# A post-norm hybrid encoder layer on 8 cores: the last tile's merge and down projections taken in two halves of 256 tokens

**Profiler page.** The page is one execution under the profiler, slowest core; times in us unless marked ns, Lnnn a source line. Parts: engine busy times, 40 slices in busy tenths (PEclk is TensorE's granted clock), DMA queues, the critical chain, the costliest instruction groups (busy, mean ns, idle before and its releaser), DMA issues.

```text
span 2649.6 us, 38856 instructions; the slowest of 8 cores (2616.7 to 2649.6 us)
## 1 busy us (share of the span) xinstructions
PE 2434.6 (92%) x13410; PEld 1245.9 (47%) x13666; DVE 1726.0 (65%) x3043; ACT 1582.4 (60%) x2354; POOL 219.1 (8%) x563
## 2 busy tenths in 40 slices
PE   6988899889889989989999999999999999998797
PEld 3544444434445444454455544454444544454343
DVE  4757764748647577564875768756776658655654
ACT  5856774538645478462775657765686648742452
POOL 2111211001210011000010001100010001100010
PEclk9989999999999999999999999999999999999898
DMA  9999687789886757855444554455445454435353
GB/s 183 193 193 183 112 151 127 184 208 186 187 165 178 220 142 195 187 165 180 150 144 135 187 186 131 140 159 165 165 150 152 159 183 142 136 111 172 106 161 120
DMA packets 119710, 430.20 MB, mean 162 GB/s; under 512 B 13280, under 2 KB 13408, under 8 KB 119520
## 3 DMA queue, kind: packets, MB, share of 16 engines
q1 hardware_dynamic: 90576, 326.23, 37.2%
q0 software_dynamic: 28944, 101.46, 24.6%
HBM read 469.84 MB, written 59.24 MB: 200 GB/s over the span
## 4 chain that ended last, share of the span: by engine, by line
PE 75%; DMA 14%; ACT 5%; DVE 3%; issue 2%; POOL 1%; ACTq 0%; POOLq 0%; SPq 0%; DVEq 0%
PE pg L606 65%; DMA sb_wsl<-w_in 4%; PE pg L831 4%; PE pg L645 3%; DMA sb_wsl<-w_up 2%; DMA sb_wsl<-scr_win 2%; DMA sb_xbf<-xT 2%; ACT sb_xbf L901 1%; DMA sb_wsl<-scr_wb 1%; PE pg L956 1%; PE pg L698 1%; DVE sb_resid L760 1%; DVE sb_resid L764 1%; DMA sb_wsl<-scr_wug 1%; PE pg L853 0%
## 5 line engine op out<-in xcount | busy, mean ns | idle before, releaser
L606 PE MATMUL pg<-sb_xbf,sb_wsl 128*128 128x512 bf16 x6232 | 1448.4, 384 | 117.8 <-DMA sb_wsl<-w_in 30.9
L606 PEld LDWEIGHTS pg<-sb_xbf,sb_wsl 128*128 128x128 bf16 x6400 | 620.6, 99 | 841.0 <-issue 163.1
L606 PE MATMUL pg<-sb_arena,sb_wsl 128*128 128x512 bf16 x1376 | 310.5, 379 | 3.7 <-DMA sb_wsl<-w_dn 2.0
L606 PEld LDWEIGHTS pg<-sb_arena,sb_wsl 128*128 128x128 bf16 x1408 | 137.2, 98 | 164.6 <-issue 2.9
L876 DVE SCALAR_TENSOR_TENSOR sb_t32a<-sb_t32a,pg 128x512 f32<-128x512 f32 x96 | 65.9, 686 | 210.2 <-PE pg L606 206.1
L941 DVE TENSOR_TENSOR sb_arena<-pg,sb_t32b 128x512 bf16<-128x512 f32 x176 | 120.6, 688 | 121.2 <-PE pg L606 118.7
L930 DVE SCALAR_TENSOR_TENSOR sb_t32b<-sb_gs,sb_cst,sb_t32b 128x512 f32<-128x512 f32 x176 | 131.4, 748 | 71.4 <-ACT sb_t32b L928 70.8
L870 ACT ACTIVATE sb_t32a<-pg 128x512 f32<-128x512 f32 x96 | 57.2, 597 | 202.0 <-PE pg L606 178.3
L925 POOL COPY sb_cy<-sb_gs 128x2 f32<-128x2 f32 x176 | 50.6, 288 | 1321.1 <-ACT sb_gs L924 1320.9
L924 ACT ACTIVATE sb_gs<-pg 128x512 f32<-128x512 f32 x176 | 104.2, 592 | 91.5 <-PE pg L606 90.5
L710 DVE SCALAR_TENSOR_TENSOR sb_sh<-sb_sh,sb_el,pg 128x128 f32<-128x128 f32 x384 | 131.3, 342 | 37.1 <-PE pg L698 34.4
(11 more groups left out here) (180 smaller groups left out, 3387.9 us busy)
## 6 DMA issues: line engine op xcount, KB each, us to landing
sb_wsl<-scr_win SPq DMA_DIRECT2D x196, 512.0 KB, 4.3
sb_wsl<-scr_wug SPq DMA_DIRECT2D x66, 512.0 KB, 4.1
sb_wsl<-w_in POOLq DMA_DIRECT2D x60, 512.0 KB, 12.7
sb_wsl<-w_up POOLq DMA_DIRECT2D x55, 512.0 KB, 7.2
sb_wsl<-scr_wuv SPq DMA_DIRECT2D x55, 512.0 KB, 3.7
sb_wsl<-scr_wdn SPq DMA_DIRECT2D x40, 512.0 KB, 3.6
scr_win<-sb_wsl SPq DMA_DIRECT2D x32, 512.0 KB, 9.5
sb_resid<-xT SPq DMA_DIRECT2D x32, 512.0 KB, 5.8
```

The source lines that it names most:

```text
L606: last = e.matmul(out, lhsT=slot[:, k * 256 + j * 128:k * 256 + (j + 1) * 128], rhs=rhs3[:, k0 + k, :], start=(k0 + k == 0), stop=(k0 + k ...
```

**Timings so far.**

- time, median of 3 runs: 2644.43 us (2641.49 to 2649.99)
- profiled execution, its own time: 2651.09 us
- span of the slowest core in it: 2649.6 us (all cores 2616.7 to 2649.6)
- TensorE (PE) busy: 2434.6 us, 92%
- VectorE (DVE), ScalarE (ACT) busy: 1726.0 us, 65%; 1582.4 us, 60%
- mean granted TensorE clock, slowest core: 0.975
- projection matmuls of 512 columns (`sb_xbf`, line 606): 6232 in 1448.4 us of PE
- projection matmuls of 256 columns (line 645): 1024 in 120.2 us of PE

**Reference program.**

```python
h = x @ w_in[l]                     # then two mixers give y_a (gated) and y_b (recurrent)
merged = sig(g_a) * (y_a @ w_branch[l, 0]) + sig(g_b) * (y_b @ w_branch[l, 1])
x = layer_norm(ALPHA * x + merged @ w_out[l], ln1_g[l], ln1_b[l])
gate, val = split(x @ ffn_w_up[l])
ffn = (gelu(causal_dwconv(gate)) * val) @ ffn_w_down[l]
ple = sig(x @ ple_w_gate[l]) * (p[l] @ ple_w_proj[l])
x = layer_norm(ALPHA * x + ffn + ple, ln2_g[l], ln2_b[l])
```

**Patch.** It acts in the last tile alone; the other seven keep their code paths, and several constants only get names. In the last tile, (a) the `w_out` projection, the first norm, the down projection, the second norm and the stores are done for tokens 0 to 255 and then for tokens 256 to 511, with matmuls of 256 columns; (b) the sums of both norms are gathered on TensorE: for each channel block ScalarE writes a bf16 copy and a bf16 square, and two matmuls against the matrix of 1/1024 add them up in two PSUM banks; (c) the first six gate projections of the feed-forward are issued as two halves, each waiting for its half of the normed input; (d) the last tile's `w_out` may use five weight slots, and its feed-forward all eight; (e) seven gate buffers, laid over the buffers of the h stage, take the place of two; (f) the second half of the down projection begins with the two weight groups still held and loads the other two again, so 18 weight loads are made there instead of 12; its stores are 256 KB each, eight instead of four.

```diff
             first = tile == 0 and pool is not WB
             if first:
...
+        def proj_h(sl, j, rhs3, RB, h):
+            if h is None:
+                return proj(sl, j, rhs3, RB)
+            v = VT(GEN)
+            fw.pe([sl] + RB, [v], lambda e, v=v: mm8(e, v.ap[:, 0:HT], sl.ap, j, rhs3[:, :, span(h)]), HT, 8)
+            return v
+
...
+        BF_ = Rot([x for hs in HB for x in hs])
+        sums = {}
+
+        def psum_stats(dj, h, i):
+            c = span(h)
+            n = TT if h is None else HT
+            if i == 0:
+                sums[h] = (VT(GEN), VT(GEN))
+            for v, f in zip(sums[h], (AF.Copy, AF.Square)):
+                y, Y = BF_.next()
+                fw.act([rbuf(h, dj)], [Y], lambda e, y=y, f=f: e.activation(out=y[:, 0:n], in_=resid[:, dj, c], func=f), n=n)
+                fw.pe([Y, CONSTB], [v], lambda e, v=v, y=y: e.matmul(
+                    v.ap[:, 0:n], lhsT=onesD[:], rhs=y[:, 0:n], start=(i == 0), stop=(i == KC - 1)), n)
...
+        def ln_fin(eps_col, h=None, last=False):
+            c = span(h)
+            n = TT if h is None else HT
+            AY, AS, RS_, NM = lnb(h)
+            if last:
+                mb, eb = sums.pop(h)
+            else:
...
+            rs, nm = lnt[:, 0, c], lnt[:, 1, c]
+            fw.act([mb], own(LNM, h, 3), lambda e, mb=mb: e.activation(out=nm, in_=mb.ap[:, 0:n], func=AF.Square), n=n)
+            fw.dve([eb, NM], own(LRS, h, 2), lambda e, eb=eb: e.tensor_tensor(out=rs, in0=eb.ap[:, 0:n], in1=nm, op=ALU.subtract), n=n)
+            fw.act([CONSTB, RS_], [RS_], lambda e: e.activation(out=rs, in_=rs, func=AF.Ln, bias=epst[:, eps_col:eps_col + 1], scale=1.0), n=n, ptrs=1, tset="L")
+            fw.act([RS_], [RS_], lambda e: e.activation(out=rs, in_=rs, func=AF.Exp, scale=-0.5), n=n, tset="L")
...
+                fw.dve([rbuf(h, dj), mb], [rbuf(h, dj)], lambda e, dj=dj, mb=mb: e.tensor_tensor(
+                    out=resid[:, dj, c], in0=resid[:, dj, c], in1=mb.ap[:, 0:n], op=ALU.subtract), n=n)
...
+        def stats(dj, rot, h=None, o=0, last=False):
+            c = span(h)
+            n = TT if h is None else HT
+            AY, AS = lnb(h)[:2]
+            i = (dj - o) % KC
+            if last:
+                psum_stats(dj, h, i)
                 return
...
+            wos = {}
+            for h in parts(t):
+                c = span(h)
+                n = TT if h is None else HT
+                for dp in range(4):
+                    if dp not in wos:
+                        wos[dp] = wload(WR if h is None else WL, f"wo{dp}", w_o[dp], SLOT, t, () if h is None else (gates["wb3", t],))
+                    for j in range(2):
+                        dj = dp * 2 + j
+                        v = proj_h(wos[dp], j, mT, VN, h)
+                        fw.dve([rbuf(h, dj), v], [rbuf(h, dj)], lambda e, dj=dj, v=v, c=c, n=n: e.scalar_tensor_tensor(
+                            out=resid[:, dj, c], in0=resid[:, dj, c], scalar=2.0 * ALPHA, in1=v.ap[:, 0:n], op0=ALU.mult, op1=ALU.add), n=n + 48)
+                        stats(dj, TA_, h, 0, t == NT - 1)
+                ln_fin(2, h, t == NT - 1)
+                for dj in range(KC):
+                    ln_chunk(dj, h)
+                    fw.act([rbuf(h, dj), CST], [XB[dj]] + ([] if h is None else [XH[h][dj]]), lambda e, dj=dj, c=c: e.activation(
+                        out=xbf[:, dj, c], in_=resid[:, dj, c], func=AF.Identity,
+                        bias=cs("ln1b", dj, 1), scale=cs("ln1g", dj, 1)), n=n, ptrs=2)
+            fw.key += 14.0 if t < NT - 1 else LAST_KEY
...
+        ft1 = ft[:].rearrange("p a b t -> p (a b t)")
+        FTB = [b for x in FT for (_, b) in x]
+        GS2 = Rot([(ft1[:, i * (TT + 2):(i + 1) * (TT + 2)], Buf(f"gt{i}")) for i in range(7)])
+
...
+            xbf, XB = xbfs[t % 2], xall(t)
+            WX = WB if t < NT - 1 else WL2
+
+            def proj_s(sl, j, ok):
+                if t < NT - 1 or not ok:
+                    return proj(sl, j, xbf, XB)
+                v = VT(GEN)
+                for h in range(2):
+                    fw.pe([sl] + XH[h], [v], lambda e, v=v, h=h: mm8(e, v.ap[:, span(h)], sl.ap, j, xbf[:, :, span(h)]), HT, 8)
+                return v
...
+                        sg = wload(WX, f"wug{fc // 2}", w_up[fc // 2], SLOT, t, (gates["wo3", t],) if fc == 0 else ())
+                    v = proj_s(sg, fc % 2, fc < SPLIT_G)
+                    g_, GS_ = (GS if t < NT - 1 else GS2).next()
+                    fw.pool([CY[fc]], [GS_] + (FTB if t == NT - 1 and fc < 7 else []), lambda e, g_=g_, fc=fc: e.tensor_copy(out=g_[:, 0:2], in_=cy[:, fc, :]), 0.25)
...
+            wds = {}
+            for h in parts(t):
+                c = span(h)
+                n = TT if h is None else HT
+                o = 4 if h == 1 else 0
+                for dq in range(4):
+                    dp = (dq + o // 2) % 4
+                    if dq >= 2 or h != 1:
+                        wds[dp] = [(k0, nk, wload(WX, f"wdn{dp}_{k0}", w_dn[dp][:, k0 * 256:(k0 + nk) * 256], nk * 256, t))
+                                   for (k0, nk) in ((0, 8), (8, 8), (16, 6))]
+                    vs = [VT(GEN), VT(GEN)]
+                    for (k0, nk, sl) in wds[dp]:
+                        for j in range(2):
+                            fw.pe([sl] + G[k0:k0 + nk], [vs[j]], lambda e, v=vs[j], sl=sl, j=j, k0=k0, nk=nk, c=c, n=n: mm8(
+                                e, v.ap[:, 0:n], sl.ap, j, arena[:, :, c], k0, nk, FC), n, nk)
...
+                        dj = dp * 2 + j
+                        v = vs[j]
+                        fw.dve([rbuf(h, dj), v], [rbuf(h, dj)], lambda e, dj=dj, v=v, c=c, n=n: e.tensor_tensor(
+                            out=resid[:, dj, c], in0=resid[:, dj, c], in1=v.ap[:, 0:n], op=ALU.add), n=n)
+                        stats(dj, TB_, h, o, t == NT - 1)
+                ln_fin(0, h, t == NT - 1)
+                for dj in range(KC):
+                    ln_chunk(dj, h)
+                    fw.act([rbuf(h, dj), CST], [rbuf(h, dj)], lambda e, dj=dj, c=c: e.activation(
+                        out=resid[:, dj, c], in_=resid[:, dj, c], func=AF.Identity,
+                        bias=cs("ln2b", dj, 1), scale=cs("ln2g", dj, 1)), n=n, ptrs=2)
+                    if dj % 2 == 1:
+                        i = dj // 2
+                        out_ops.append(fw.dma("sp", s_o[i], [rbuf(h, 2 * i), rbuf(h, 2 * i + 1)], [], lambda e, i=i, t=t, c=c: e.dma_start(
+                            out=outT[t, :, i * 1024:(i + 1) * 1024].rearrange("p (k t) -> p k t", t=TT)[:, :, c],
+                            in_=resid[:, 2 * i:2 * i + 2, c]), 1024 * n))
```

More of the change, by code:

```diff
@@ L14 @@
 TT = 512
+HT = 256
 DFF = 2816
@@ L28 @@
 H_SPAN = 40.0
-B_KEY, B_SPAN = 0.0, 170.0
-R_KEY, R_SPAN = 172.0, 130.0
-U_KEY, U_EARLY = -18.0, 2
-GBATCH = 4
+B_KEY = 0.0
+B_SPAN = 170.0
+R_KEY = 172.0
+R_SPAN = 130.0
+U_KEY = -18.0
+U_EARLY = 2
+GBATCH = 4
+SPLIT_G = 6
+SPLIT_V = 0
+LAST_KEY = 30.0
+X_AFTER = ()
+X_FIRST = ("wb0", "wb0")
+X_KEY = -110.0
+X_MUL = 1.5
+ACT_C = 0.215
+DVE_C = 0.19
+LAT = 0.15
+DMA_C = 300.0
+DMA_H = 330.0
+DMA_L1 = 1.0
+DMA_L2 = 1.2
+SLACK_A = 0.6
+SLACK_O = 0.2
+SET_PEN = 12.0
+LATE_STORE = ()
+CAST_TILES = {"win2": 0, "win3": 0, "win4": 0, "win5": 0, "win0": 2, "win1": 2, "win6": 1, "win7": 2, "wa": 1, "wb":
+              0, "wo": 0, "wug": 1, "wuv": 2, "wpg": 1, "wdn": 2}
+FIRST_KEY = 15.0
+FIRST_RATE = 2.0
+PAIR_KEY = 25.0
+MUL_A = 1.0
+MUL_D = 1.0
+SHIFT = (0.0, 0.0, 0.0, 0.0, 0.0, 0.0, 0.0, 0.0, 0.0)
 _CST = {}
@@ L235, in pe @@
     def pe(self, ins, outs, fn, cols, n=1):
-        return self._record("pe", ins, outs, fn, n * (cols / 2400.0 + 0.0025))
+        op = self._record("pe", ins, outs, fn, n * (cols / 2400.0 + 0.0025))
+        for b in ins:
+            st = self.held.pop(id(b), None)
+            if st is not None:
+                op.gate.append(st)
+                st.indeg += 1
+        return op
     def act(self, ins, outs, fn, n=512, ptrs=0, tset=None):
-        return self._record("act", ins, outs, fn, 0.215 + n / 1200.0 + 0.093 * ptrs, tset)
+        return self._record("act", ins, outs, fn, ACT_C + n / 1200.0 + 0.093 * ptrs, tset)
     def dve(self, ins, outs, fn, n=512, cost=None):
-        return self._record("dve", ins, outs, fn, (cost if cost is not None else 0.16 + n / 960.0) + 0.03)
+        return self._record("dve", ins, outs, fn, (cost if cost is not None else DVE_C - 0.03 + n / 960.0) + 0.03)
     def pool(self, ins, outs, fn, cost):
@@ L337, in schedule @@
             if op.dsem is not None:
-                b = max(dma_free, st + 1.0)
-                dma_free = b + op.nbytes / (300000.0 if q_cast(op) else 330000.0)
-                end = dma_free + 1.2
+                b = max(dma_free, st + DMA_L1)
+                dma_free = b + op.nbytes / (1000.0 * (DMA_C if q_cast(op) else DMA_H))
+                end = dma_free + DMA_L2
             else:
@@ L457, in build @@
```

(93 more changed lines are left out.)

60 lines of the change are left out of this document (15 added, 45 removed).

**Predicted.** It saw TensorE idle mainly in the last tile's two norm gaps, 17.0 and 20.4 us, with ScalarE limiting the first. Terms -9 - 1 - 2 - 8 + 4 = -16 us gave 2628 us; it predicted 2629, 8 in 10 for 2620 to 2640.

**Effect.** Run time stayed within half a per cent, down by 0.48%.

The kernel with the change takes 2634.28 us (median of 8 runs) against 2643.72 us before (median of 8 runs made beside them). The ratio is 0.9952 with a 95% interval from 0.9932 to 0.9971: about 12.7 us faster, with 8 to 18 us as the interval (the two medians lie 9.4 us apart), and clear of noise. The prediction said 2629 us, 2620 to 2640.

The account below looks back on a forecast made before the run.

Parts of the forecast that it names:

- The first gap, -9: Around the last tile's first norm: half 0's gate projections fill the gap, ScalarE limits; 7 to 9 of 17 us stay.
- The clock, -1: After the first norm's gap: a shorter gap keeps TensorE's clock, counted as minus 1 us.
- A stop of TensorE at 2557.7 us, -2: In the last tile's feed-forward: the extra gate buffers may take out a 2.5 us stop, counted as minus 2 us.
- The tail, -8: After the last down matmul: only half a tile remains, running sums gone; 20.4 us becomes 12 to 13 us.
- The sums on TensorE, +4: Last tile's norms: 64 sum matmuls of 256 columns take 7 us, about half outside idle time, plus 4 us.
- The way to be slower, a wait of 1 us at each of 32 sum pairs: In TensorE's in-order queue: waits for ScalarE's copies add 32 us, time about 2660 us; slower at all given 0.07.
- The six extra loads of the down projection: In the last tile's down projection: the extra weight loads lie under about 40 us of matmuls with eight slots.

**Why the prediction was right, and what it mis-sized.**

The main cause of the gain is the cut of the last tile into two halves: the norm of the first half runs, wholly or in part, under the other half's matmuls, and half 0's first gate projections run while half 1 is normed. With the halves and the sums of the norms left on VectorE, the last tile's stretch from `w_out` to the end fell from 184.3 to 173.8 us; with the sums on TensorE and no halves it stayed at 184.2; with both it is 171.2. All three had the wider weight slots and gate buffers of the change in the feed-forward; taken away from the change, these give back 5.1 to 6.5 us of the 13.1.

Point by point, with the five terms of the predicted sum (-9, -1, -2, -8, +4, in all -16 us; measured -12.7 us in the timed runs, with 8 to 18 as their interval, and -13.1 us in the records of the profiled runs):

- **The first gap, -9: measured -10.7** (17.0 to 6.3 us). The prediction said that half 0 is normed while half 1 is projected, and that half 0's gate work then fills the wait for half 1. So it was: with those gate projections issued whole again, the gap is 13.7 us and the stretch 6.7 us longer. The limit that it named, ScalarE, is the one that TensorE's waits show: 3.8 us in this gap, all for ScalarE's copies. VectorE was as busy (5.95 us of 6.30, ScalarE 6.05), but its last block for these copies was done 0.7 us before ScalarE turned to it. What the prediction did not see is that with the halves and the sums left on VectorE the gap is still 12.5 us; the other 6.2 came with the sums on TensorE, below.
- **The clock, -1: not there.** The prediction took it that a shorter gap keeps TensorE's clock. The granted clock was at 0.50 after the 6.3 us gap as after the 17 us gap. 48 half matmuls took 7.08 us after the shorter gap, where at the 0.109 us of the down projection (381 in 41.68 us) they take 5.3: about 1.8 us, against 1.7 us in the kernel before.
- **A stop of TensorE at 2557.7 us, -2: misread.** The prediction read it off the chain of waits, which leaves TensorE there for ScalarE and VectorE. The chain is the path back from the last instruction; it does not say that the engine it left stood idle. TensorE's own timeline of the kernel before has one unbroken run over that time (first line; the second belongs to the tail):

```profile
2496.91 81.30 PE L606 MATMUL pg<-sb_xbf,sb_wsl 128*128 128x512 bf16 x359 [12.07 <-ACT sb_xbf L901]
...
2624.66 5.78 PE L606 MATMUL pg<-sb_arena,sb_wsl 128*128 128x512 bf16 x25
```

  The gate stretch went from 96.2 to 95.5 us, so these two terms together were -0.7 instead of -3.
- **The tail, -8: measured -7.9** (19.1 to 11.2 us), in part by luck. The prediction set 20.4 us before against 12 to 13 after. Its start was again read off the chain, which leaves TensorE at 2629.2 us; the last down matmul ended at 2630.4 (second line above), and the tail before was 19.1 us. And it counted a table load of 1.28 us that stood in the tail before and is gone from it, because half 0's norm loads that table earlier. The two errors of some 1.3 us cancel in the difference. Nor were all prices halved: an output on ScalarE takes 598 ns for half the tokens against 807 for all. VectorE's subtract and multiply, 416 and 421 ns long but started 0.33 us apart, pace six of the eight outputs. Groups of the kernel after, from 2620 us to the end (busy, mean ns | idle before):

```profile
L1115 ACT ACTIVATE sb_resid<-sb_resid,sb_cst 128x256 f32<-128x256 f32 x8 | 4.6, 598 | 0.9 <-DVE sb_resid L863 0.6
L858 DVE TENSOR_TENSOR sb_resid<-sb_resid,pg 128x256 f32<-128x256 f32 x8 | 3.3, 416 | 0.1
L863 DVE TENSOR_TENSOR sb_resid<-sb_resid,sb_lnt 128x256 f32<-128x256 f32 x8 | 3.2, 421 | 0.0
```

- **The sums on TensorE, +4: measured about +6** (2.5 us more in `w_out`, 3.4 in the down projection). The prediction put about half of the 64 sum matmuls outside idle time; the first gap and the tail of the kernel after hold no more than 10 and 4 of them, so some 50 run inside the full projections. The 6 us count the halves' own cost in: without the sums, the halved projections take 14.4 and 38.8 us, 0.4 and 0.6 us more than before, so the sums themselves cost about 5 us. What they give back was not in the prediction as a term: with them the first gap is 6.2 us shorter than with the halves and the sums on VectorE. There VectorE was busy for 12.26 of 12.50 us of the gap, and it loses the running sums; the order in TensorE's queue, which held half 0's gate work back by some 5 us, has a share in it that no run separates. The sums' net worth is 2.6 us by the traces, and only beside the halves; the timed runs do not resolve it.
- **The way to be slower, a wait of 1 us at each of 32 sum pairs: did not happen.** TensorE waited for ScalarE's copies four times, 4.2 us in all, most of it in the first gap, and not at all in the down projection before its last matmul. The waits of the kernel after, from 2460 us to the end:

```profile
PE pg L834 <- ACT sb_hb L833: 4.2, 4, 2.5
PE pg L656 <- DVE sb_vn L991: 1.6, 1, 1.6
PE pg L656 <- ACT sb_xbf L1014: 0.3, 1, 0.3
```

- **Slots and gate buffers.** The prediction gave the eight slots no term of their own and gave the buffers one for the wrong reason. With two gate buffers instead of seven the end came 5.1 us later, with three slots instead of eight 5.4 us later, with both 6.5 us later. They are no gain by themselves: with the tile whole, the sums on TensorE and both of them in place, the gate stretch was only 1.1 us shorter than before. They are what lets six projections of half 0 start before half 1 is ready. With two buffers, 16 of 48 matmuls ran ahead; TensorE then waited 3.72 us and went on at a granted clock of 0.50. With three slots, 32 ran ahead, and waits for weights of 2.5 and 0.6 us came on top. The six extra loads of the down projection cost nothing that shows: TensorE is busy for 41.68 of its 41.70 us.

So the sum came out some 3 us too good: two terms (-3) were nearly empty and the sums cost 2 us more than said, while the first gap gave 1.7 us more.

What stays open: half 0's gate work could have begun about 2.2 us earlier, since its input was complete at 2481.31 us and TensorE's queue held it behind half 1's sums until 2483.53. Another order was not tried.

**What to carry to other kernels.**

Where the last tile has nothing to overlap with, cut it in two, so that one half's norm runs under the other half's matmuls; but count in the buffers that let the first half's next work start, since here taking them away gave back 5 to 6.5 of 13 us. Moving sums to another engine is a trade, and its worth hangs on what else was done: here it cost TensorE about 5 us either way and came out 2.6 us ahead beside the halves, where the first gap shrank by 6.2 us, and even without them. A wait that looks short can cost its length and the clock's fall besides, as the 5.1 us for a wait 3.4 us longer show. And before a stop of the main engine, or the end of its work, goes into a sum, look for it in that engine's own timeline, not in the chain of waits.

**What the runs showed of the hardware.**

A gap of 6.3 us in which TensorE still ran ten short matmuls (2.48 us of it) set its clock back as a gap of 17 us with three (1.27 us) did. Windows of 2 us of the kernel before (first three lines) from its restart:

```profile
2497.00:2499.00 2.00, 2.00 (x6) 0.61 (x6) 2.00 (x5) 0.00 (x0) 0.00 (x0) 0.50 0.00 0
2499.00:2501.00 2.00, 2.00 (x8) 0.78 (x7) 0.25 (x1) 0.49 (x1) 0.00 (x0) 0.64 0.00 0
2501.00:2503.00 2.00, 2.00 (x11) 0.94 (x10) 1.01 (x2) 1.58 (x4) 0.25 (x2) 1.00 0.00 0
```

The same of the kernel after, from the restart behind its shorter gap:

```profile
2483.60:2485.60 2.00, 2.00 (x11) 1.39 (x10) 1.72 (x5) 1.11 (x3) 0.00 (x0) 0.50 0.00 0
2485.60:2487.60 2.00, 2.00 (x14) 1.55 (x12) 2.00 (x7) 1.62 (x3) 0.00 (x0) 0.65 0.00 0
2487.60:2489.60 2.00, 2.00 (x21) 1.79 (x19) 2.00 (x7) 1.81 (x4) 0.00 (x0) 1.00 0.00 0
```

Both run at 0.50 (1.2 GHz) first and at 1.00 (2.4 GHz) by the third window; 0.64 and 0.65 are means over a change between the two. The Trainium skill, "TensorE: Matmul & The Clock Gate", Part 1, says that in three kernels the events of this clock gate showed only the half and the full ratio, and nothing between. The rows agree: each begins at 0.50 and ends at 1.00.

With two gate buffers instead of seven, the clock fell a second time: 16 matmuls ran, TensorE then stood still for 3.72 us, and the next 3.3 us of matmuls ran at 0.51 after 0.97 in the wait.
